# A two-layer hybrid encoder trunk on 8 cores: every second weight load issued by GpSimd instead of SyncE

## The edit

Two engines walk through the same list. SyncE issues the loads at even places, GpSimd those at odd places, each on its own queue. The waits in front of a load, its slot, its address and its semaphore are the same as before; what is gone is that one engine issues all in the order of the list. The last load (place 287) and both its halves are GpSimd's; the stores of the output stay with SyncE.

```diff
         @block.sync
         def _(sp):
             for at, (kind, i, slot, before) in enumerate(PLAN):
+                if at % 2:
+                    continue
                 allowed = under_way(at)
...
+        @block.gpsimd
+        def _(pool):
+            for at, (kind, i, slot, before) in enumerate(PLAN):
+                if at % 2 == 0:
+                    continue
+                allowed = under_way(at)
+                if allowed is not None and at >= allowed:
+                    first, nth = SLOT_OF[PLAN[at - allowed][:2]]
+                    pool.wait_ge(slot_loaded[first].sem, 16 * nth)
+                if before is not None:
+                    was, n = before
+                    if was == "ada":
+                        pool.wait_ge(mod_cols.sem, ADA_BLOCK * (n + 1))
+                    else:
+                        pool.wait_ge(blocks_used.sem, n + 1)
+                if kind == "ada":
+                    pool.dma_start(ada_buf[slot][:], io["ada"][i]).then_inc(slot_loaded[slot].sem, 16)
+                elif i == BLOCKS - 1:
+                    pool.dma_start(ring[slot][:, 0:BLOCK - DK, :],
+                                   io["stream"][i][:, 0:BLOCK - DK, :]).then_inc(slot_loaded[slot].sem, 16)
+                    pool.dma_start(ring[slot][:, BLOCK - DK:, :], io["stream"][i][:, BLOCK - DK:, :]).then_inc(
+                        end_loaded.sem, 16)
+                else:
+                    pool.dma_start(ring[slot][:], io["stream"][i]).then_inc(slot_loaded[slot].sem, 16)
```

## What the kernel has to compute

```python
for l in range(DEPTH):
    mod = (cond @ ada_w[l] + ada_b[l]).reshape(b, N_MOD, 1, D_MODEL)
    ...
    h = modulate(rmsnorm(x, ffn1_norm[l]), sh1, sc1)
    x = x + 0.5 * g1 * swiglu(h, ffn1_wi[l], ffn1_wo[l])
    h = modulate(rmsnorm(x, mix_norm[l]), sh2, sc2)
    y = hybrid_mixer(h, cos, sin, w_in[l], w_gate[l], ...)   # attention, pooling, conv, short conv
    x = x + g2 * y
    h = modulate(rmsnorm(x, ffn2_norm[l]), sh3, sc3)
    x = x + 0.5 * g3 * swiglu(h, ffn2_wi[l], ffn2_wo[l])
```

## The kernel as it stood

| | before |
|---|---|
| median of 3 runs | 921.4 us (921.17 to 957.21) |
| the profiled execution | 922.04 us, span 920.0 us on core 5 (912.4 to 920.0) |
| TensorE busy | 767.2 us (83%) |
| VectorE busy | 535.9 us (58%) |
| ScalarE busy | 264.4 us (29%) |
| GpSimd busy | 0.2 us |
| DMA, SyncE's queue | 301.22 MB, 97.5% of the 16 engines' span |
| HBM read | 302.10 MB, 329 GB/s over the span |
| chain that ended last | DMA 51%, TensorE 30%, VectorE 14% |

### Its profile

The page is one execution under the profiler, slowest core; times in us unless marked ns, Lnnn a source line. Parts: engine busy times, 40 slices in busy tenths (PEclk is TensorE's granted clock), DMA queues, the critical chain, the costliest instruction groups (busy, mean ns, idle before and its releaser), DMA issues.

```text
span 920.0 us, 11597 instructions; the slowest of 8 cores (912.4 to 920.0 us)
## 1 busy us (share of the span) xinstructions
PE 767.2 (83%) x4605; PEld 627.6 (68%) x4605; DVE 535.9 (58%) x1123; ACT 264.4 (29%) x435; POOL 0.2 (0%) x4
## 2 busy tenths in 40 slices
PE   4299898799899879989699897999899955677765
PEld 3298788699899869989587665887699611222321
DVE  2765544523589967542798878989679741410000
ACT  2201000000201034210776657877521130030000
POOL 0000000000000000000000000000000000000000
PEclk9599999989999979999999999999999988989999
DMA  9999999999999999999999999999999999999996
GB/s 267 330 341 337 327 342 334 328 342 332 343 331 334 337 336 333 333 336 335 330 343 338 333 333 334 342 339 331 341 323 320 340 336 337 323 302 340 334 341 220
DMA packets 42251, 303.11 MB, mean 329 GB/s; under 512 B 4691, under 2 KB 5076, under 8 KB 5590
## 3 DMA queue, kind: packets, MB, share of 16 engines
q1 hardware_dynamic: 41760, 301.22, 97.5%
q10 hardware_dynamic: 438, 1.16, 0.4%
HBM read 302.10 MB, written 0.26 MB: 329 GB/s over the span
## 4 chain that ended last, share of the span: by engine, by line
DMA 51%; PE 30%; DVE 14%; ACT 3%; issue 1%; SPq 1%; ACTq 0%; DVEq 0%
DMA ring<-stream_in 43%; PE bank L614 16%; DMA ada_buf<-ada_in 6%; PE bank L727 4%; PE bank L728 4%; DVE ada_buf L1386 4%; PE bank L729 4%; DMA small<-small_in 2%; DVE conv_out L1657 2%; DVE odd_taps L1657 2%; DVE ring_lo L1431 1%; ACT w_hi L1095 1%; PE bank L632 1%; SPq L577 1%; PE bank L758 0%
## 5 line engine op out<-in xcount | busy, mean ns | idle before, releaser
L614 PE MATMUL bank<-h,ring 128*128 128x128 f32 (+3 forms) x2176 | 310.0, 303 | 36.8 <-ACT h L1127 20.9
L614 PEld LDWEIGHTS bank<-h,ring 128*128 128x128 f32 x2176 | 301.4, 197 | 46.8 <-issue 19.3
L1386 DVE SCALAR_TENSOR_TENSOR ada_buf<-ada_buf,cond 128x1024 f32<-128x1024 f32 x144 | 171.4, 1218 | 41.9 <-DMA ada_buf<-ada_in 38.1
L1431 DVE TENSOR_TENSOR ring_lo<-ring,w_hi 128x1024 fp32r<-128x1024 f32 x132 | 155.1, 1220 | 20.8 <-ACT w_hi L1095 20.0
L1095 ACT ACTIVATE w_hi<-ring 128x1024 fp32r<-128x1024 f32 x132 | 135.3, 1062 | 58.7 <-DMA ring<-stream_in 33.5
L632 PE MATMUL bank<-ring,h 128*64 128x512 f32 (+2 forms) x384 | 76.2, 533 | 42.6 <-DMA ring<-stream_in 40.2
L727 PE MATMUL bank<-w_hi,h_hi 128*128 128x512 f32 x192 | 74.4, 388 | 13.8 <-DVE h_lo L1420 7.0
L632 PEld LDWEIGHTS bank<-ring,h 128*64 128x64 f32 x384 | 25.6, 140 | 88.1 <-DMA ring<-stream_in 52.9
L729 PE MATMUL bank<-ring_lo,h_hi 128*128 128x512 f32 x192 | 73.6, 383 | 0.0
L728 PE MATMUL bank<-w_hi,h_lo 128*128 128x512 f32 x192 | 73.2, 381 | 0.0
L614 PE MATMUL bank<-first_act,ring 128*128 128x192 f32 x352 | 59.7, 334 | 4.6 <-DMA ring<-stream_in 4.6
(11 more groups left out here) (204 smaller groups left out, 624.1 us busy)
## 6 DMA issues: line engine op xcount, KB each, us to landing
ring<-stream_in SPq DMA_DIRECT2D x214, 1024.0 KB, 30.2
ada_buf<-ada_in SPq DMA_DIRECT2D x72, 1024.0 KB, 32.2
ring<-stream_in SPq DMA_DIRECT2D x2, 512.0 KB, 9.2
x<-x_in ACTq DMA_DIRECT2D x1, 768.0 KB, 14.2
small<-small_in ACTq DMA_DIRECT2D x1, 290.5 KB, 20.8
out_x<-end_x SPq DMA_DIRECT2D x2, 128.0 KB, 1.7
mats<-ident_in ACTq DMA_DIRECT2D x1, 64.0 KB, 17.2
cond<-c_in ACTq DMA_DIRECT2D x1, 4.0 KB
```

The costliest lines, as they stand in the source:

```text
L614: mm = nc.tensor.matmul(out, ring[slot_at(b)][:, i, :], rhs, start=start, stop=stop)
L1386: V.scalar_tensor_tensor(w, w, 1.0, cond[:], ALU.mult, ALU.mult, accum_out=mods[:, i:i + 1]).then_inc(mod_cols.sem, 1)
L1431: V.tensor_tensor(ring_lo[slot_at(b)][:, i:i + HALF_BLOCK, :], ring[slot_at(b)][:, i:i + HALF_BLOCK, :], w_hi[g % HI_BUFS][:].bitcast(F32) ...
```

## Expected

The prediction took loads filling the DMA engines to bound the kernel from start to end: 921.4 + 3 (last blocks) + 2 (idle engines near the end) + 1 (start) = 927 us, between 914 and 960 us; within 2%: 0.66.

## Timing with the edit

Run time went up by 0.75%.

| | before | after |
|---|---|---|
| median of the runs | 921.3 us (4 runs) | 927.12 us (4 runs, 926.66 to 928.41) |
| ratio to before | 1 | 1.0075, 95% interval 1.0058 to 1.0091 |
| span, slowest core | 920.0 us (core 5) | 926.1 us (core 1) |
| spans of all cores | 912.4 to 920.0 us | 918.0 to 926.1 us |
| mean granted TensorE clock, by die | 0.951 and 0.953 | 0.941 and 0.941 |

The kernel became 0.75% slower, 6.9 us of 921.

What follows compares the result with a forecast made beforehand.

Steps and rivals of the forecast that it cites:

- What bounds the kernel: Whole span: loads keep the 16 DMA engines busy 97.5% of it; SyncE as issuer is not the limit.
- The way up: Slower rival: GpSimd's queue transfers slower on some engines; 3% of rate costs 27 us, near 955 us; over 2% slower: 0.27.
- the way down: Faster rival: two queues fill gaps, rate rises from 335 to 345 GB/s, about 900 us; over 2% faster: 0.07.
- 288 loads and 902 us: All weight loads: 1 MB takes 3.1 us of the DMA engines from either queue, 902 us for 288.
- Idle engines where few loads are under way: Near the end: pairs landing together leave one load in flight; DMA share drops 0.01 to 0.02 over 120 us, about 2 us.
- The last block beside the one before it: At the end: the last two blocks land together, so work on the earlier one comes after both, an estimated 3 us.
- The start: At the start: loads of ScalarE's queue share with two queues instead of one; 1 us should stay.
- An unchanged rate over the first 215 loads: Most of the run: a load takes 3.1 us from either queue, and GpSimd's microsecond more per issue is hidden.

## Afterwards

### Why the prediction held, and where its steps did not

The forecast was 927 us, within 2%, and the kernel took 927.12 us, 6.9 us or 0.75% more than before. That the number came out so close is luck in part: two terms of the sum were too large, one was too small, and a loss that the sum did not have stood in for the rest. The forecast was measured on a first chip; the experiments ran on a second and a third.

**The main cause: two queues over the last 72 loads.** Of the 287 loads, the last 72 are the ones of which no more than four, and in the end three, are under way at once. Alternating only in these 72 made the kernel slower by 0.57% (0.24 to 0.90) on the second chip and by 0.44% (0.14 to 0.75) on the third, where the whole change cost 0.50% (0.09 to 0.91). Alternating only in the first 215 cost nothing (ratio 0.9974, 0.9942 to 1.0007). In the two profiled executions of the first chip the mean span of the cores rose by 6.7 us, from 915.9 to 922.6, and 4.0 us of it lie in this part: 3.6 us from the landing of the load at place 214 to the last landing (224.4 and 228.0 us), 0.4 us behind it.

**What bounds the kernel: right.** Loading kept the 16 DMA engines busy for 97.5% of the span before, and for 48.8 and 48.4% through two queues after. No byte was saved. The issuer was not the limit: with all loads issued by GpSimd, which needs 0.53 us for one instead of SyncE's 0.33, the kernel took 1.002 times the time of before (0.9987 to 1.0052), and the mean span of its cores was 1.4 us longer. So GpSimd's queue and its slower issue explain at most a small part of the loss. The way up that the forecast named, slow transfers on GpSimd's queue, did not come about: that queue alone moved 338.0 GB/s near the end. Nor did the way down, a rate that two queues raise: between 100 and 640 us it was 334.0 GB/s after and 335.5 before. The forecast counted 288 loads and 902 us for them where there are 287, which give 899; nothing else in it hangs on that.

**Idle engines where few loads are under way, 2 us: right in kind, too small.** The forecast had the DMA share drop by 0.01 to 0.02 near the end, as loads of two queues land together and leave little under way. Between 810 and 900 us it went from 0.996 to 0.982 in the mean of the cores, and the rate from 332.4 to 326.0 GB/s, 2% less or 1.7 us. About three quarters of that is the idle share, the rest packets that took 393.6 ns on average instead of 391.1. Over all of the last 72 loads the loss was 3.6 us. Loads did not land there as pairs, as the forecast had it: among the last 32 loads two landings were less than 0.7 us apart in 1% of the cases. They came at uneven distances, though, and out of order: the median of the shorter half of the distances was 2.3 us and of the longer half 4.2 us, with one queue 2.8 and 3.4. On the second chip the balance is another: with the last 72 split the share was 0.995 instead of 1.000, and the packets took 392.5 ns instead of 385.8 and 384.1 with one queue at the end. With six loads under way the two rates were the same, 336.6 GB/s with two queues and 336.2 with one. That shows that the lower rate depends on how few loads are under way; it does not show that the lost time comes back, for with six the mean span was 3.7 us over before with two queues and 3.2 us with one. Why packets take longer with two queues and three loads under way, and not with six, no run here shows.

TensorE's lower clock is not behind the lower rate. The granted clock between 810 and 900 us was 0.958 before and 0.875 after in the mean of the cores; but with the first 215 split it was 0.838 there, and the rate 338.5 GB/s. And in that stretch both issuers of the slowest core waited for landings, SyncE for 89.0 us in 14 waits and GpSimd for 68.4 us in 13, with one more wait of 11.0 us for TensorE.

**The last block beside the one before it, 3 us: 0.4 us here, though the event exists.** The forecast had the two land together, so that the work on the earlier one would come behind both. In the kernel that was forecast the last load waited until the load three places ahead had landed; on the slowest core it went out at 915.14 us, and landed at 921.0 us, 3.4 us behind its predecessor, which had come at 917.6 us. What comes behind the last landing took 5.0 us before and 5.4 us after, as the mean of the cores. With only the last 72 split, on the third chip, the forecast event did come, and more than that: on five of the eight cores the block before the last landed last of all, and 7.6 to 9.2 us followed it. The mean over that execution's eight cores was 7.4 us, against 4.8 to 5.3 us in the four executions with one queue at the end. So which of the last two blocks lands first is not settled with two queues, and this term ranged from 0.4 us to about 2 us.

**The start, 1 us: wrong.** The small inputs did land later, 29.6 us after their issue instead of 20.8, and TensorE's first block began at 49.8 us instead of 41.0. But the loads did not wait for that: the load at place 20 had landed at 75.9 us in the mean of the cores, against 75.8 us before. The 8.8 us lay off the path.

**An unchanged rate over the first 215 loads: missed on the first chip, and open.** The load at place 214 had landed 2.7 us later than before. The rate was 1.5 GB/s lower between 100 and 640 us, and between 640 and 720 us, a stretch in which the last 72 loads begin, it was 325.1 instead of 331.6 GB/s, with a DMA share of 0.968 instead of 0.991. On the second chip nothing of it is seen in time: with the first 215 split the rate was 337.4 GB/s between 100 and 640 us, against 333.9 and 335.6 with one queue there, and place 214 landed at 681.8 us, against 686.2 and 686.0; only the rate between 640 and 720 us was lower, 329.6 GB/s against 333.5. On the third chip the mean span was 1.5 us longer with the whole change than with the last 72 alone (0.2 to 3.1). TensorE ran at a lower granted clock there and held the loads up at times, which can hide such a difference. Whether the 2.7 us of the first chip are due to the two queues, or to how that one profiled execution went, stays open.

### What to carry to other kernels

In a kernel whose loads fill the DMA engines, a second issuing queue brought nothing, and it cost where few loads were under way. It changes the order of landing, and a limit on loads under way, or a last block that counts on landing last, has to be looked at again when a second queue is added. More loads under way brought the rate back here but not the time. And a forecast that is right in its sum is worth taking apart by stretches: here the terms of 3, 2 and 1 us were 0.4, 3.6 and 0 us, and 2.7 us came from where none was forecast.

### What was not expected of the hardware

- While many loads are queued, loads of the two queues land as pairs almost to the instant. On core 1 of the kernel after, places 101 and 102 landed at 336.41 and 336.23 us, and 103 and 104 at 343.50 and 343.29 us; with one queue the landings are 3.1 us apart (331.41, 334.58, 337.88 and 340.72 us on core 5).
- Loads of two queues overtake one another. In the last stretch place 278 landed at 893.40 us and place 277 at 896.21, and again 284 at 913.09 and 283 at 915.12 us; the largest such turn was 5.3 us. The limit then waits for the later one. In the traces with one queue no load overtook another.
- One load's 16 parts do not land together. The median time between the first and the last was 2.1 to 2.8 us by core over the last 32 loads of the kernel before, and 7.2 to 11.0 us over places 180 to 214, where the queue was deep; after, 1.9 to 2.3 and 7.6 to 11.6 us.
- GpSimd as the only issuer of 301 MB cost little: ratio 1.002 (0.9987 to 1.0052).
- On the second chip a core's granted clock shows in its span, although loading bounds it most of the time: with the kernel before, cores granted less than 0.885 over the span took 918.0 us on average, cores granted 0.915 to 0.935 took 907.9 us.
